# Row sums from rows loaded by ScalarE, the pool halo from 32 tokens in four-byte form, the output in three banks, two chunks ordered by parts

**Profiler page.** How to read it: one execution, slowest core, us unless ns; L and a number is a source line. 1 busy time by engine, 2 the same in 40 slices (tenths; PEclk the granted TensorE clock), 3 DMA queues, 4 the chain that set the end, 5 groups by cost and what they waited for, 6 DMA issues and landing times.

```text
span 218.0 us, 3771 instructions; the slowest of 8 cores (217.2 to 218.0 us)
## 1 busy us (share of the span) xinstructions
PE 209.3 (96%) x1393; PEld 178.5 (82%) x1393; DVE 150.6 (69%) x308; ACT 103.7 (48%) x196; POOL 118.6 (54%) x121
## 2 busy tenths in 40 slices
PE   7989999999999999899999999999999999999994
PEld 5878888978687989799988899898878879987541
DVE  2299999657789999999999999994237372222102
ACT  5494484343545498553638437666082505220100
POOL 0289929578808299999989648796901000000200
PEclk9999999999999999999999999999999999999999
DMA  5899797304682315341343434236799999130002
GB/s 135 204 334 276 205 293 203 81 9 102 140 260 73 80 45 145 88 128 51 99 130 114 144 103 125 63 101 120 241 171 254 327 293 350 57 93 6 0 0 96
DMA packets 16434, 31.28 MB, mean 143 GB/s; under 512 B 2336, under 2 KB 8608, under 8 KB 16160
## 3 DMA queue, kind: packets, MB, share of 16 engines
q1 hardware_dynamic: 16272, 31.04, 50.4%
q10 hardware_dynamic: 144, 0.00, 0.0%
HBM read 30.51 MB, written 0.52 MB: 142 GB/s over the span
## 4 chain that ended last, share of the span: by engine, by line
PE 53%; DVE 17%; POOL 16%; issue 6%; DMA 3%; ACT 2%; SPq 1%; DVEq 0%; ACTq 0%; POOLq 0%
PE ps L410 8%; PE ps L745 8%; DVE sq_sum L1098 7%; PE ps L412 7%; PE ps L411 7%; POOL own_lo L1335 7%; PE ps L819 6%; POOL rk L1361 4%; DMA x_raw<-in_xT 3%; PE ps L640 3%; PE ps L726 3%; PE ps L710 2%; DVE relus L1150 2%; POOL nl L1366 2%; POOL nl L1375 2%
## 5 line engine op out<-in xcount | busy, mean ns | idle before, releaser
L1335 POOL TENSOR_TENSOR own_lo<-raw,own_hi 128x512 fp32r<-128x512 f32 (+2 forms) x32 | 43.2, 1366 | 10.5 <-ACT own_hi L901 10.0
L1150 DVE TENSOR_SCALAR_CACHE_REDUCE relus<-scores,cand 128x1024 uint8<-128x1024 f32 x32 | 40.6, 1269 | 0.0
L901 ACT ACTIVATE own_hi<-raw 128x512 fp32r<-128x512 f32 (+2 forms) x32 | 18.7, 592 | 17.5 <-DMA raw<-in_w_own 8.9
L410 PE MATMUL ps<-wa_hi,hT_hi 128*128 128x468 f32 x64 | 24.7, 387 | 1.0 <-DVE hT_lo L1091 0.6
L411 PE MATMUL ps<-wa_lo,hT_hi 128*128 128x468 f32 x64 | 24.3, 380 | 0.0
L412 PE MATMUL ps<-wa_hi,hT_lo 128*128 128x468 f32 x64 | 24.1, 376 | 0.0
L1434 POOL TENSOR_SCALAR gtmp<-gss 128x4 f32<-128x4 f32 x1 | 0.2, 193 | 40.2 <-ACT osq L1065 40.2
L410 PE MATMUL ps<-wg_hi,hT_hi 128*128 128x288 f32 x64 | 20.6, 322 | 0.3
L410 PE MATMUL ps<-wv_hi,hT_hi 128*128 128x288 f32 x64 | 18.9, 296 | 0.5 <-PE ps L412 0.3
L411 PE MATMUL ps<-wg_lo,hT_hi 128*128 128x288 f32 x64 | 18.9, 295 | 0.0
L411 PE MATMUL ps<-wv_lo,hT_hi 128*128 128x288 f32 x64 | 18.9, 295 | 0.0
(11 more groups left out here) (232 smaller groups left out, 523.1 us busy)
## 6 DMA issues: line engine op xcount, KB each, us to landing
raw<-in_w_own SPq DMA_DIRECT2D x16, 256.0 KB, 2.8
wo<-in_w_out SPq DMA_DIRECT2D x8, 512.0 KB, 8.6
x_raw<-in_xT SPq DMA_DIRECT2D x14, 256.0 KB, 5.6
xu_first<-in_x SPq DMA_DIRECT2D x8, 256.0 KB, 6.7
raw<-in_w_a SPq DMA_DIRECT2D x8, 234.0 KB, 5.0
raw<-in_w_own SPq DMA_DIRECT2D x8, 224.0 KB, 2.9
w_aq<-in_w_own SPq DMA_DIRECT2D x2, 768.0 KB, 8.2
raw<-in_w_gv SPq DMA_DIRECT2D x8, 192.0 KB, 2.5
```

Source lines behind the costliest of these rows:

```text
L410: mm(out, a_hi, b_hi, start=start, stop=False, **more)
L901: run(own_hi[m % RING][:, 0:own_width(m)], raw[:, i % RAW, 0:own_width(m)], ACT.Copy).then_inc(own_rounded, 1)
L1150: link(vec.tensor_scalar(out=seen[:, 0:S], in0=scores[:, :], scalar1=threshold, scalar2=None, op0=op, op1=ALU.add, accum_out=cnt[:, :]))
L1335: gp.tensor_tensor(own_lo[m % RING][:, 0:width], raw[:, own_at(m) % RAW, 0:width], own_hi[m % RING][:, 0:width].bitcast(F32), ALU.subtract ...
```

**Old kernel.**

- median of 3 runs: 220.02 us (219.98 to 220.19)
- profiled execution, its own time: 219.73 us
- its span, slowest core: 218.0 us
- TensorE busy: 209.3 us (96%)
- VectorE, ScalarE, GpSimd busy: 150.6, 103.7, 118.6 us
- granted TensorE clock, all cores: 0.998 to 1.000
- DMA, mean: 143 GB/s; 258 to 337 GB/s in 10 to 35 us
- by engine on the chain that ended last: PE 53%, DVE 17%, POOL 16%, issue 6%, DMA 3%

**Task.**

```python
def hybrid_layer(x, ...):
    h = rms_norm(x, norm_g)                       # x * rsqrt(mean(x*x) + eps) * gain
    aq, ak, av, az, iq, ik, iw, pu, pz, gq, gk, gv, gg, gz = split_columns(h @ w_in)
    # A: 6 heads x 64, keys chosen by an indexer: the 256 best of relu(iq.ik) * iw
    ya = sparse_attention(q, k, v, iq, ik, iw) * silu(az)
    # B: per group of 64 channels, mean over a trailing window of 2, 4, 8, 16, minus u
    yb = pool_mixer(pu, pool_w, pool_scale) * silu(pz)
    # C: gated linear attention, 4 heads, d_k 48, d_v 96
    yc = rms_norm(gla_chunked(gq, gk, gv, glog), gla_out_gain) * silu(gz)
    return x + concat([ya, yb, yc]) @ w_out
```

**Modification.** Four things. (1) ScalarE loads the rows of x themselves, tile by tile into two buffers, and sums their squares with an accumulating Square; the squares of xT, their additions by VectorE and the products with ones go. Tiles 0 and 1 are squared after the pieces 11 and 13 of xT, 2 to 4 after the last piece, 5 to 7 after the rounding of w_iq. (2) The halo's pool columns are no longer made in the chunks 8 to 15 but from the 32 last tokens before the own tile, by eight four-byte matmuls in slot 10, from weights w_pu (1 MB) that the queue loads after the eighth w_g tile and ahead of chunk m = 17; the pooling follows in slot 12 and its map in slot 14. (3) The output product is made in three banks of 512, 256 and 256 columns. (4) In chunks 0 and 1 of the first projection the three parts are done over two or four tiles at a time.

```diff
@@ -352,7 +356,6 @@
                         sp.wait_ge(hT_ready, pieces(i - 8))
-                        sp.wait_ge(x_squared, i - 7)
                     sp.dma_start(x_raw[:, i % 8, :], d["xT"][k * P:(k + 1) * P, 512 * half:512 * half + 512]).then_inc(xT_in[i % 8], 16)
@@ -367,10 +370,16 @@
             sp.dma_start(pscale[:, :], d["pscale"]).then_inc(scale_in, 16)
+            sp.wait_ge(rstd_ready, 1)
+            for j in range(P // HB):
+                sp.dma_start(r_halo[HB * j:HB * (j + 1), :], rstd[P - HB:P, HALO:HALO + 1]).then_inc(halo_in, 16)
             load_to(own_at(13))
...
             sp.dma_start(band[:, :, :, :], d["band"]).then_inc(band_in, 16)
+            load_to(own_at(13) + 4)
+            sp.wait_ge(b_made, T)
+            sp.dma_start(w_pu[:, :, :], d["w_pu"]).then_inc(pu_in, 16)
             load_to(own_at(34))
@@ -455,29 +464,38 @@
-            for k in range(K):
+            def by_parts(k, first, end):
+                group = [(bank[t][:, 0:WA], hT_hi[:, k, tiles(t)], hT_lo[:, k, tiles(t)]) for t in range(first, end)]
+                if k == 0:
+                    pe.wait_ge(w0_rounded, 1)
+                    pe.wait_ge(hi_ready, first // 2 + 1)
+                else:
+                    pe.wait_ge(w_ready, k)
+                    pe.wait_ge(hi_ready, pieces(2 * k + first // 4))
+                for out, h_hi, _ in group:
+                    mm(out, h_hi, wa_hi[:, k, :], start=(k == 0), stop=False)
                 if k == 0:
                     pe.wait_ge(w0_split, 1)
-                else:
-                    pe.wait_ge(w_ready, k)
+                for out, h_hi, _ in group:
+                    mm(out, h_hi, wa_lo[:, k, :], start=False, stop=False)
+                pe.wait_ge(hT_ready, first // 2 + 1 if k == 0 else pieces(2 * k + first // 4))
+                for out, _, h_lo in group:
+                    mm(out, h_lo, wa_hi[:, k, :], start=False, stop=False)
+            for t in range(0, T, 2):
+                by_parts(0, t, t + 2)
+            for t in range(0, T, 4):
+                by_parts(1, t, t + 4)
+            for k in range(2, K):
+                pe.wait_ge(w_ready, k)
                 for t in range(T):
-                    if k == K - 2 and t == T - 1:
-                        pe.wait_ge(ms_ready, 1)
-                    if k == 0 and t % 2 == 0:
-                        pe.wait_ge(hT_ready, t // 2 + 1)
-                    elif t % 4 == 0:
+                    if t % 4 == 0:
                         pe.wait_ge(hT_ready, pieces(2 * k + t // 4))
                     last = three(bank[t][:, 0:WA], hT_hi[:, k, tiles(t)], hT_lo[:, k, tiles(t)], wa_hi[:, k, :], wa_lo[:, k, :],
-                                 k == 0, k == K - 1)
+                                 False, k == K - 1)
                     if k == K - 1:
                         last.then_inc(a_made, 1)
-                    if k == K - 2 and t == T // 2 - 1:
-                        pe.wait_ge(sq_added, 2 * K)
-                        for u in range(T):
-                            last = mm(bank[T - 1][:, SSC + u:SSC + u + 1], sq_sum[:, tiles(u)], ones[:, :], start=False, stop=(u == T - 1),
-                                      skip_group_check=True)
-                        last.then_inc(ss_made, 1)
                     if k == K - 1 and t == T // 2 - 1:
@@ -504,11 +522,6 @@
                              hi[:, 0:OWN_W[b]], lo[:, 0:OWN_W[b]], k == 0, k == K - 1)
-                if b == PG_:
-                    if k == 0:
-                        pe.wait_ge(z_kept, 3)
-                    last = three(bank[4][:, 0:PW], hT_hi[:, k, tiles(HALO)], hT_lo[:, k, tiles(HALO)],
-                                 hi[:, 0:PW], lo[:, 0:PW], k == 0, k == K - 1)
                 last.then_inc(own_used, 1)
@@ -582,10 +595,21 @@
+            def halo():
+                pe.wait_ge(z_kept, 4)
+                pe.wait_ge(pu_in, 16)
+                pe.wait_ge(h_halo_ready, 1)
+                for k in range(K):
+                    rows = slice(HB * (k % 4), HB * (k % 4) + HB)
+                    last = mm(bank[4][rows, 0:PW], h_halo[:, k, :], w_pu[:, k, :], start=(k < 4), stop=(k >= 4))
+                last.then_inc(halo_made, 1)
             def pooled():
...
                 pe.wait_ge(own_kept, PG_ + 1)
+                pe.wait_ge(halo_kept, 1)
                 for g in range(PG):
@@ -686,12 +710,14 @@
                     suffix(s - 9)
-                if s == 9:
+                if s == 10:
+                    halo()
+                if s == 12:
                     pooled()
                 if s == 13:
-                    pool_map()
                     turn_queries()
                 if s == 14:
+                    pool_map()
                     logits(0, 0)
@@ -811,12 +837,12 @@
-            def out(first, end, half):
-                cols = slice(512 * half, 512 * half + 512)
+            def out(first, end, part):
+                cols = slice(*OUT_PARTS[part])
                 for k in range(first, end):
...
                     turned = mix[:, tiles(k)] if k < PAIRS else mixT[:, k, :]
-                    last = mm(bank[2 + half], turned, wo[:, k, cols], start=(k == 0), stop=(k == K - 1))
+                    last = mm(bank[2 + part][:, 0:cols.stop - cols.start], turned, wo[:, k, cols], start=(k == 0), stop=(k == K - 1))
                 return last
@@ -839,12 +865,15 @@
             out(0, 3, 1)
+            out(0, 3, 2)
             pe.wait_ge(mix_c, 1)
...
             out(3, 5, 1)
+            out(3, 5, 2)
             pe.wait_ge(mixT_kept, 2)
...
             out(5, 8, 1).then_inc(out_made, 1)
+            out(5, 8, 2).then_inc(out_made, 1)
@@ -861,19 +890,35 @@
                 run(hT_hi[:, 0, first:end], flat(x_raw[:, 0:2, :])[:, first:end], ACT.Copy, scale=norm_g[:, 0:1]).then_inc(hi_ready, 1)
-            for i in range(2 * K):
+            def load_rows(t):
+                if t >= 2:
+                    act.wait_ge(x_squared, t - 1)
+                act.dma_start(x_nat[:, t % 2, :], d["x"][tiles(t), :]).then_inc(xn_in[t % 2], 16)
+            def square_rows(t):
+                act.wait_ge(xn_in[t % 2], 16 * (t // 2 + 1))
+                run(x_nat[:, t % 2, :], x_nat[:, t % 2, :], ACT.Square, accum_out=row_ss[:, t:t + 1]).then_inc(x_squared, 1)
+                if t + 2 < T:
+                    load_rows(t + 2)
+            for i in range(2, 2 * K):
                 k, cols = i // 2, slice(512 * (i % 2), 512 * (i % 2) + 512)
-                if k:
-                    act.wait_ge(xT_in[i % 8], 16 if i < 10 else 32)
-                    run(hT_hi[:, k, cols], x_raw[:, i % 8, :], ACT.Copy, scale=norm_g[:, k:k + 1]).then_inc(hi_ready, 1)
-                if i >= 4:
-                    act.wait_ge(sq_added, i - 1)
-                run(sq_sum[:, cols] if k == 0 else x_sq[:, i % 2, :], x_raw[:, i % 8, :], ACT.Square).then_inc(x_squared, 1)
+                act.wait_ge(xT_in[i % 8], 16 if i < 10 else 32)
+                run(hT_hi[:, k, cols], x_raw[:, i % 8, :], ACT.Copy, scale=norm_g[:, k:k + 1]).then_inc(hi_ready, 1)
+                if i == 5:
+                    load_rows(0)
+                    load_rows(1)
+                if i in (11, 13):
+                    square_rows(i // 2 - 5)
+            for t in range(2, 5):
+                square_rows(t)
             act.wait_ge(iq_in, 16)
             act.wait_ge(hT_ready, len(PIECES))
-            act.wait_ge(sq_added, 2 * K)
             run(flat(wiq_hi[:, :, :]), flat(w_iq[:, :, :]), ACT.Copy).then_inc(wiq_rounded, 1)
+            for t in range(5, T):
+                square_rows(t)
             r_own = rstd[:, OWN:OWN + 1]
@@ -973,8 +1018,7 @@
                     act.wait_ge(q_summed, 1)
-                    run(pg_tok[:, :], bank[3][:, 0:PW + GKW], ACT.Copy, scale=r_own)
-                    run(u_halo[:, :], bank[4][:, 0:PW], ACT.Copy, scale=rstd[:, HALO:HALO + 1]).then_inc(own_kept, 1)
+                    run(pg_tok[:, :], bank[3][:, 0:PW + GKW], ACT.Copy, scale=r_own).then_inc(own_kept, 1)
                 if s == 9:
@@ -985,7 +1029,11 @@
                     keep_suffix(2 * s - 23)
-                if s == 10:
+                if s == 11:
+                    act.wait_ge(halo_made, 1)
+                    act.wait_ge(halo_in, 16 * (P // HB))
+                    run(u_halo[:, :], bank[4][:, 0:PW], ACT.Copy, scale=r_halo[:, :]).then_inc(halo_kept, 1)
+                if s == 13:
                     act.wait_ge(pooledT_made, 1)
@@ -1082,25 +1129,17 @@
                                          in1=hT_hi[:, 0, first:end].bitcast(F32), op0=ALU.mult, op1=ALU.subtract).then_inc(hT_ready, 1)
-            for i in range(2 * K):
+            for i in range(2, 2 * K):
                 k, half = i // 2, i % 2
                 cols = slice(512 * half, 512 * half + 512)
-                if k:
-                    dve.wait_ge(hi_ready, pieces(i))
```

(57 more changed lines are left out.)

**Predicted.** TensorE, busy 96% of the span, was taken to bound the kernel. 220.0 - 0.5 (start) + 6.0 (middle) + 1.0 (halo products) - 0.3 (end) = 226.2, given as 225.8 us since TensorE may recover some, range 221.5 to 229.0.

**Effect.** Change in run time: +9.0%.

The changed kernel took 240.2 and 239.3 us, against 220.0 us before: the ratio is 1.0898, 95% interval 1.086 to 1.0936. The forecast was 225.8 us, at most 229.0. In many executions of these kernels some cores ran at a lower clock throughout (near 258 us for the changed kernel), and the times and spans here are of executions, or of cores, without that. The profiled execution has spans of 235.5 to 238.5 us by core, with a mean granted clock of 0.950 to 0.957.

A forecast was written before the change was run, and what follows sets the result against it.

The forecast's parts named there:

- The start: Row loads and sums before the first evictions: tile 7 squared near 45 to 46, rstd about when it did; -0.5 us.
- The forecast's 3.2 us: Start: ones products (1.86 us), the wait behind them (0.46) and some 0.9 around the second chunk go; hidden unless row sums are timely.
- The standstill at the second key turn: Middle: w_pu waits for the eighth w_g tile, chunk m = 17 stands behind it; TensorE stands still about 8 us.
- The net of +6.0 us: Middle: standstill of about 8 us, against 2.9 us of halo matmuls removed, of which GpSimd's pace lets some 1.8 through.
- The halo products and the end: Eight four-byte halo products of 256 columns where TensorE has no slack, +1.0 us; last addition on 256 columns alone, -0.3 us.
- The rival named: w_pu lands in some 3 us, row sums early enough for the start's 3.2 us; near 218.5 us; chance of faster 0.13.

**Why the prediction was wrong.**

The main cause of the measured outcome is TensorE standing still twice, for 10.51 us before the index queries and for 8.65 us before the second key turn, and working at half clock for about 5 us after each. With the row sums made as before the spans fell by some 9 us, and with the halo's weights taken out of the weight queue and the sums as before the kernel took 224.9 us in place of 240. On the slowest core the two are 19.2 us of waits and about 4.6 us of clock, less the 2.8 and 1.2 us that TensorE had gained before them; with 1.05 us for the new halo products and 0.34 us back at the end that is the 20.5 us by which its span grew.

The stretch of the kernel before in which its load of 512 KB landed in 4.0 us (x_own, issued at 192.92 us), from which the forecast priced the new loads:

```profile
193.00:197.00 4.00, 4.00 (x68) 3.31 (x68) 0.67 (x2) 1.53 (x4) 0.00 (x0) 1.00 0.47 131
```

- **The start.** The forecast had rstd, the scale that the first evictions wait for, come about when it did and booked -0.5 us. Measured: rstd 8.5 us later (53.29 against 44.75) and +10.3 us with the clock, the larger miss. The step that failed is the price of a load of rows, "a load of 512 KB landed in 4.0 us". That load ran in the quiet stretch above, at 131 GB/s. The table of that kernel already showed 258 to 337 GB/s from 10 to 35 us, where the first rows would be loaded. Eight tiles of 512 KB came on top. The six loads issued from 14 to 39 us landed in 6.5 to 9.0 us, the two issued behind them in 3.4 and 3.8, and with two buffers each load waited for a square two tiles back; so the last square was at 51.8 us and not at 45 to 46. With the sums made from xT again the spans were some 9 us shorter, and with w_pu off the weight queue in both kernels the difference was 11.0 us (235.9 against 224.9). Five buffers for two brought the last square 5.6 us forward and the time nothing that stands out (239.6 us against 240.2 and 239.3), since GpSimd then waited for w_g chunks of the same full DMA engines ahead of rstd. The Trainium skill, page "DMA: Bandwidth & Descriptors", section "Issuing engines are not separate DMA queues", says that loads issued by different engines run on the same 16 DMA engines and interleave; by that rule the trace agrees: the row loads went out on ScalarE's queue, and w_iq on the other queue landed in 12.1 us instead of 6.9.
- **What the start should have given back.** The forecast's 3.2 us (1.86 for the products with ones, 0.46 for the wait behind them, 0.9 around the second chunk) was near: TensorE stood ready for the index queries at 45.18 instead of 47.94, 2.76 us earlier, with the second chunk starting at 11.72 instead of 12.18. All of it went into the wait.
- **The standstill at the second key turn.** Its chain was forecast as it came (eighth tile, w_pu, chunk m = 17, its rounding, the copy of the keys), with "about 8 us" for the 8.65 measured. The net of +6.0 us (8 less 1.8 is 6.2) was too small: measured +9.5, of which 7.46 are the wait less what the halo's removal let through (1.2 us where 1.8 was forecast), and 2.05 the half clock.
- **The clock.** No term of the sum had it. The kernel before never left full clock (0.998 to 1.000), so no row of it priced a standstill; two long ones were forecast or near, and what TensorE does after one was not asked. It cost 2.53 us after the first wait (by the traces: 27.55 us from the index queries to the key sums, and 25.0 wherever that wait is absent) and 2.05 us after the second, where products that filled the wait kept the clock at 1.00 and took that much off the following stretch. The Trainium skill, page "TensorE: Matmul & The Clock Gate", section "HAM oscillation — how this bites in real kernels", tells of a kernel whose waits for DMA bring the array back to its lower clock each time. By that section the trace agrees: 0.50 of full clock, which is 1.2 of 2.4 GHz, after both waits.
- **The halo products and the end.** Eight four-byte products in 32-column groups took 1.0 us as forecast, and the last addition gave 0.34 us where 0.3 was forecast.
- **The rival named** (w_pu lands in 3 us and the row sums are early, 218.5 us) did not come about: w_pu landed in 6.7 us. Even with the sums from xT, two weight chunks ahead of the wait for the eighth tile and w_pu in quarters behind them, with no wait over 1.7 us at a key turn, the kernel took 224.1 us against 220.7 on the same chip. On its two slowest cores the clock still fell to half behind waits of 1.3 to 1.7 us. On another core at full clock moving the halo out of the chunks took 2.9 us of TensorE work (24 products 0.12 us apart) from a stretch that GpSimd paces, so that only about 1.35 us of it show, and put a load, a GpSimd addition (0.73 us) and 1.0 us of products where TensorE then waited 3.4 us for the chunks' splits, 1.1 before. How that remainder divides between the load, the addition and the clock was not tried.

Not tried alone, and so left open, are the three output banks and the order by parts; their share stands on the traces (-0.34 us, and 0.46 us at the second chunk).

**What to carry to other kernels.**

Price a new load by loads that landed in the stretch where it will run, and look there at the GB/s and the busy share of the DMA engines first: here they went from 0.72 to 0.96 busy, and the added loads delayed the others though another engine issued them. When a change puts a wait into an in-order queue, list what stands behind it and who consumes that, to the end of the chain; about half of this kernel's second standstill was the wait and half the megabyte. And a long standstill of TensorE costs more than its length: the two here, of 8.65 and 10.51 us, cost 2.05 and 2.53 us more.

**What the runs showed of the hardware.**

- A standstill of 3.1 us was followed by a stretch at a mean clock of 0.66, one of 1.0 us by none below 1.00, in two cores of the run with the row sums from xT and w_pu on ScalarE's queue.
- The length of a wait alone did not tell what the clock did: in the run with two weight chunks ahead of the wait one of 1.38 us on core 7 (with one of 1.28 us 9 us before it) was followed by 0.50, and one of 1.39 us on core 0 (with one of 1.27 us before it) by 1.00 throughout.
- Four-byte products of 32 columns, run without a gap from 44.81 us in place of the first wait, did not keep the clock: it was 0.50 from 50 to 60 us. Products of 256 columns from 114.0 us did, at 1.00 throughout.
- The same 1 MB load landed in 4.7 to 6.7 us by core on SyncE's queue in the changed kernel, and in 4.7 to 6.9 us on ScalarE's.
